# Residual streams packed in SBUF, loaded and stored in two contiguous runs per partition

### What is the reference?

```python
def _layer(x, buf_a, buf_b, h0, p):
    x = x + 0.5 * rmsnorm(swiglu(rmsnorm(x, g_ffn1_pre), w_ffn1_gate, w_ffn1_up, w_ffn1_down), g_ffn1_post)
    m, nba, nbb, hl = mixer(rmsnorm(x, g_mix_pre), buf_a, buf_b, h0, p)   # short conv + RG-LRU branches
    x = x + rmsnorm(m, g_mix_post)
    x = x + 0.5 * rmsnorm(swiglu(rmsnorm(x, g_ffn2_pre), w_ffn2_gate, w_ffn2_up, w_ffn2_down), g_ffn2_post)
    return x, nba, nbb, hl
```

### Which lines change?

The buffer of a stream has its feature blocks one after the other at the stream's own length, without the gap up to 348, as they lie in DRAM. So a part of a load or store is one contiguous run in each partition on both sides. Parts go from four to two (5.5 KB per partition each) except for the first load. The first weight unit is issued once the second part of stream 0 has landed; stream 1 is issued once that unit has landed. The rates by which the scheduler orders the engines change too, and the sample state is fetched while lane 0 is in its second pass over the weights.

```diff
-IO_RATE = 220e3
+IO_RATE = 165e3
...
-                    t_dma["pool"] = max(t_dma["pool"], st) + 0.5 * o.xfer
+                    t_dma["pool"] = max(t_dma["pool"], st) + 0.45 * o.xfer
...
-        xs = sb("xs", [128, 3, KC, NS], F32)
+        xs = sb("xs", [128, 3, KC * NS], F32)
...
+        def xv(sm):
+            return xs[:, sm.xb, 0:KC * sm.n].rearrange("p (k t) -> p k t", k=KC)
...
-        def load_stream(sm, parts=4, extra=()):
-            src = blk(xin, sm.tok0, sm.n)
...
-                dst = xs[:, sm.xb, k0:k1, 0:sm.n]
...
+        def move_stream(sm, parts, out, extra=(), rate=IO_RATE):
             step = KC // parts
             ids = []
             for p_ in range(parts):
+                a, b = p_ * step * sm.n, (p_ + 1) * step * sm.n
+                chip = xs[:, sm.xb, a:b]
+                dram = (yout if out else xin)[:, KC * sm.tok0 + a:KC * sm.tok0 + b]
+                dst, src = (dram, chip) if out else (chip, dram)
+                keys = [R_xs(kc, sm) for kc in range(p_ * step, (p_ + 1) * step)]
+                ids.append(S.dma("sp", f"{'y' if out else 'x'}{sm.xb}p{p_}",
+                                 lambda e, dst=dst, src=src: e.dma_start(out=dst, in_=src), (b - a) * 512,
+                                 reads=keys if out else (), writes=() if out else keys, extra_deps=extra, rate=rate))
             return ids
...
+        def load_stream(sm, parts=2, extra=(), rate=IO_RATE):
+            return move_stream(sm, parts, False, extra, rate)
...
-        def store_stream(sm, parts=4):
...
+        def store_stream(sm, parts=2):
+            out_events.extend(move_stream(sm, parts, True))
...
-        x0 = load_stream(SM[0])
+        x0 = load_stream(SM[0], parts=4, rate=300e3)
         S.dma("sp", "cpar", lambda e: e.dma_start(out=par[:, :], in_=par_d[:, :]), 128 * NPV * 32, writes=["par"])
-        ring_fill(extra=[x0[1]], limit=2)
-        x1 = load_stream(SM[1], extra=[x0[-1]])
+        ring_fill(extra=[x0[1]], limit=1)
+        x1 = load_stream(SM[1], extra=[ring["id"]])
         ring_fill(limit=8)
...
         load_stream(SM[2], extra=[ring["id"]])
-        S.dma("sp", "cst", lambda e: e.dma_start(out=stT[:, :, :], in_=stin.rearrange("p (k t) -> p k t", k=KC)),
-              128 * KC * NST_IN * 4, writes=["stT"])
-        cp(SO[:, :, 0:16], stT[:, :, 16:32], ["stT"], ["SO_a"])
-        cp(SO[:, :, 32:64], stT[:, :, 48:80], ["stT"], ["SO_b"])
...
                 if p0 == 30:
                     norm_stats(SM[2], True)
+                if p0 == 80:
+                    S.dma("sp", "cst", lambda e: e.dma_start(out=stT[:, :, :], in_=stin.rearrange("p (k t) -> p k t", k=KC)),
+                          128 * KC * NST_IN * 4, writes=["stT"])
+                    cp(SO[:, :, 0:16], stT[:, :, 16:32], ["stT"], ["SO_a"])
+                    cp(SO[:, :, 32:64], stT[:, :, 48:80], ["stT"], ["SO_b"])
```

More of the change, by code:

```diff
@@ L207, in op, with dma @@
         return o.idx
-    def dma(self, engname, semkey, fn, nbytes, reads=(), writes=(), extra_deps=()):
+    def dma(self, engname, semkey, fn, nbytes, reads=(), writes=(), extra_deps=(), rate=None):
         deps = self._deps(reads, writes)
@@ L212, in dma @@
         issue = 0.7 if engname == "pool" else 0.1
-        o = Op(len(self.ops), engname, fn, deps, 2.0, "d", semkey=semkey, issue=issue, xfer=nbytes / (DMA_RATE if engname == "pool" else IO_RATE))
+        o = Op(len(self.ops), engname, fn, deps, 2.0, "d", semkey=semkey, issue=issue, xfer=nbytes / (rate or (DMA_RATE if engname == "pool" else IO_RATE)))
         o.qprev = self.last_dma_on_queue.get(engname)
@@ L610, in build_program @@
         S.op("dve", lambda e: e.memset(SO[:, :, 102:104], 0.0), writes=["SO_c"], dur=0.1)
-        def blk(ap, tok0, n):
-            return ap[:, KC * tok0:KC * (tok0 + n)].rearrange("p (k t) -> p k t", k=KC)
-        def load_stream(sm, parts=4, extra=()):
-            src = blk(xin, sm.tok0, sm.n)
+        def xv(sm):
+            return xs[:, sm.xb, 0:KC * sm.n].rearrange("p (k t) -> p k t", k=KC)
+        def move_stream(sm, parts, out, extra=(), rate=IO_RATE):
             step = KC // parts
@@ L619, in load_stream @@
             for p_ in range(parts):
-                k0, k1 = p_ * step, (p_ + 1) * step
-                dst = xs[:, sm.xb, k0:k1, 0:sm.n]
-                key = f"x{sm.xb}p{p_}"
-                ids.append(S.dma("sp", key, lambda e, dst=dst, k0=k0, k1=k1: e.dma_start(out=dst, in_=src[:, k0:k1, :]),
-                                 step * sm.n * 512, writes=[R_xs(kc, sm) for kc in range(k0, k1)], extra_deps=extra))
-            return ids
+                a, b = p_ * step * sm.n, (p_ + 1) * step * sm.n
[6 more added lines that the diff above has]
+                                 reads=keys if out else (), writes=() if out else keys, extra_deps=extra, rate=rate))
+            return ids
+        def load_stream(sm, parts=2, extra=(), rate=IO_RATE):
+            return move_stream(sm, parts, False, extra, rate)
         out_events = []
-        def store_stream(sm, parts=4):
[L630 to L638, removed]
+        def store_stream(sm, parts=2):
+            out_events.extend(move_stream(sm, parts, True))
         ring = {"wp": 0, "live": [], "next": 0, "slot": {}}
@@ L696, in norm_stats @@
                 for kc in range(KC):
-                    add_square(xs[:, sm.xb, kc, 0:n], [R_xs(kc, sm)], sm, kc, rpre[:, l, 0:n], ("rpre", l), 1.0, 2)
+                    add_square(xv(sm)[:, kc, :], [R_xs(kc, sm)], sm, kc, rpre[:, l, 0:n], ("rpre", l), 1.0, 2)
                 rms_finish(sum_squares(sm, Bank()), sm, rpre, "rpre")
@@ L704, in norm_stats @@
                 sq, key = sqb[:, l, qb, 0:n], ("sqb", l, qb)
-                act(sq, xs[:, sm.xb, kc, 0:n], AF.Square, [R_xs(kc, sm)], [key])
+                act(sq, xv(sm)[:, kc, :], AF.Square, [R_xs(kc, sm)], [key])
                 ps = mm_group(bank, n, [ones[:, :]], [sq], reads=[key, "ones"],
@@ L723, in norm_apply @@
             for kc in range(KC):
-                stt(hbf[l][:, kc, 0:n], xs[:, sm.xb, kc, 0:n], pcol(gvi, kc), rv,
+                stt(hbf[l][:, kc, 0:n], xv(sm)[:, kc, :], pcol(gvi, kc), rv,
                     ALU.mult, ALU.mult, [R_xs(kc, sm), key, "par"], [R_h(kc, l)])
@@ L742, in post_norm_residual @@
                 yk = src_res(o2, l) + src_res(o2 + 1, l)
-                xv = xs[:, sm.xb, o2:o2 + 2, 0:n]
+                xr = xv(sm)[:, o2:o2 + 2, :]
                 xk = [R_xs(o2, sm), R_xs(o2 + 1, sm)]
                 tt(yv, yv, rb, ALU.mult, yk + [("rstd", l)], yk)
-                tt(xv, xv, yv, ALU.add, xk + yk, xk)
+                tt(xr, xr, yv, ALU.add, xk + yk, xk)
         def wv(wp, off, kc_n, cols):
```

### What did one profiled run look like?

The page is one execution under the profiler, slowest core; times in us unless marked ns, Lnnn a source line. Parts: engine busy times, 40 slices in busy tenths (PEclk is TensorE's granted clock), DMA queues, the critical chain, the costliest instruction groups (busy, mean ns, idle before and its releaser), DMA issues.

```text
span 1732.5 us, 29809 instructions; the slowest of 8 cores (1720.0 to 1732.5 us)
## 1 busy us (share of the span) xinstructions
PE 1567.2 (90%) x10392; PEld 1019.7 (59%) x10392; DVE 779.6 (45%) x1553; ACT 707.1 (41%) x1351; POOL 127.6 (7%) x245
## 2 busy tenths in 40 slices
PE   1999987999999499998999999938999889999996
PEld 0666554666666266664566666625666456666664
DVE  3221687635423252158873631304214887554214
ACT  2223566526323132246853632203124665455122
POOL 2000000001001100000000100100100000010000
PEclk9999989999999799999999999978999899999998
DMA  9966814759467935681565945692677145675552
GB/s 177 186 97 92 144 25 80 128 110 149 73 107 118 193 82 96 120 145 27 99 115 106 156 75 95 121 165 49 102 134 130 25 89 111 129 126 91 94 93 66
DMA packets 46289, 187.10 MB, mean 108 GB/s; under 512 B 4672, under 2 KB 12992, under 8 KB 38464
## 3 DMA queue, kind: packets, MB, share of 16 engines
q0 software_dynamic: 34704, 167.26, 57.4%
q1 hardware_dynamic: 11440, 17.93, 3.7%
HBM read 343.48 MB, written 8.95 MB: 203 GB/s over the span
## 4 chain that ended last, share of the span: by engine, by line
PE 82%; DMA 9%; ACT 3%; issue 2%; DVE 2%; SPq 0%; DVEq 0%; ACTq 0%; POOLq 0%
PE P L535 82%; DMA xs<-xin 5%; DMA yout<-xs 2%; DMA wring<-wall 2%; ACT sgb L576 1%; ACT L576 1%; DVE sgb L598 1%; DVE hy L584 1%; ACT hy L576 0%; ACT sqf L576 0%; DVE xs L584 0%; ACT big L576 0%; DVE rpre L584 0%; SPq L623 0%; ACT rstd L576 0%
## 5 line engine op out<-in xcount | busy, mean ns | idle before, releaser
L535 PE MATMUL P<-hy,wring 128*128 128x346 bf16 (+3 forms) x7296 | 1131.1, 315 | 35.2 <-ACT sgb L576 14.3
L535 PEld LDWEIGHTS P<-hy,wring 128*128 128x128 bf16 x7296 | 720.5, 99 | 416.0 <-issue 43.0
L535 PE MATMUL P<-big,wring 128*128 128x346 bf16 (+1 forms) x2880 | 445.3, 309 | 0.0
L535 PEld LDWEIGHTS P<-big,wring 128*128 128x128 bf16 x2880 | 279.1, 97 | 146.3
L576 ACT ACTIVATE sgb<-P 128x346 f32<-128x346 f32 (+1 forms) x408 | 182.6, 461 | 426.8 <-PE P L535 370.4
L584 DVE TENSOR_TENSOR big<-P,sgb 128x346 bf16<-128x346 f32 (+1 forms) x264 | 135.2, 518 | 373.0 <-PE P L535 339.8
L659 POOL DMA_DIRECT2D wring<-wall x240 | 126.8, 534 | 1546.4 <-PE P L535 1528.1
L576 ACT ACTIVATE hy<-P,dpar 128x346 f32<-128x346 f32 (+1 forms) x144 | 78.7, 547 | 261.4 <-PE P L535 261.4
L584 DVE TENSOR_TENSOR rstd<-rstd,sqf 128x346 f32<-128x346 f32 (+1 forms) x108 | 56.1, 519 | 228.7 <-ACT sqf L576 228.7
L535 PE MATMUL P<-sqb,ones 128*128 128x346 bf16 (+1 forms) x120 | 30.3, 318 | 104.8 <-DVE sqb L584 104.6
L576 ACT ACT_TABLE_LOAD x65 | 83.4, 1283 | 25.1 <-PE P L535 18.9
(11 more groups left out here) (58 smaller groups left out, 614.5 us busy)
## 6 DMA issues: line engine op xcount, KB each, us to landing
wring<-wall POOLq DMA_DIRECT2D x132, 512.0 KB, 9.0
wring<-wall POOLq DMA_DIRECT2D x60, 1024.0 KB, 9.2
wring<-wall POOLq DMA_DIRECT2D x48, 704.0 KB, 7.8
xs<-xin SPq DMA_DIRECT2D x16, 346.0 KB, 16.2
yout<-xs SPq DMA_DIRECT2D x16, 346.0 KB, 4.3
xs<-xin SPq DMA_DIRECT2D x8, 348.0 KB, 9.1
yout<-xs SPq DMA_DIRECT2D x8, 348.0 KB, 5.8
wrgs<-wrg POOLq DMA_DIRECT2D x1, 512.0 KB, 55.2
```

The lines of the kernel that those rows point to most:

```text
L535: ins = e.matmul(out, lhs_list[k], rhs_list[k], start=(start and k == 0), stop=(stop and k == nk - 1))
```

### What were the times without the change?

| | |
|---|---|
| time, median of 3 | 1735.79 us (1731.98 to 1978.35) |
| profiled execution's own time | 1734.12 us |
| its span, slowest core (0) | 1732.5 us |
| spans of the 8 cores | 1720.0 to 1732.5 us |
| granted TensorE clock, mean of a core | 0.964 to 0.968 |
| TensorE matmul busy | 1567.2 us, 90% |
| VectorE, ScalarE busy | 779.6 us (45%), 707.1 us (41%) |
| GpSimd (weights) queue | 167.26 MB, 57.4% of 16 engines |
| SyncE (x, y, state) queue | 17.93 MB, 3.7% of 16 engines |

### What was predicted before the run?

TensorE, busy for 90% of the span, was taken as the bound. Gains of 15 us at the start and 18 at each of two reloads, less 2 at the end, make 49: from 1735.8 to about 1687 us, range 1660 to 1716.

### Faster or slower?

New time over old: 0.9663, so faster.

The changed kernel takes 0.9663 of the time before, 95% interval 0.9635 to 0.9691: compared runs of 1675.4 and 1676.2 us beside 1732.0 to 1735.8 us of before. (The median over all four of its runs, 1721.7 us, also counts two in which the cores were granted a lower clock; the comparisons leave such runs out.) That is 58 us, 3.4%; 1687 us was predicted, 1660 to 1716 as range.

The account below looks back on a forecast made before the run.

Parts of the forecast that it names:

- The mechanism: At both reloads of x: queues alternate by packet, so 5.5 KB runs raise x from 57 to about 107 GB/s.
- 18 us saved at each of the two gaps: TensorE's two waits while a stream is stored and its buffer reloaded: each was to shrink by 18 us.
- the 2.4 us that the forecast took off at each gap: At each reload, halves leave four squares instead of two after the last landing, costing 2.4 us.
- I count 15 us: Kernel start: lane 0's Ln and Exp go ahead of lane 1's squares, TensorE starts near 18 not 37; 15 us gained.
- The stores' larger last part costs about 2 us: Kernel end: the last part of the stores is larger with halves, a loss of about 2 us.
- worth little by itself: Kernel start: moving the state's 384 KB off the crowded start was given little worth and no time in the sum.
- 15 + 18 + 18 - 2 = 49: Whole kernel: gains at the start and at two reload gaps, less a loss at the end, 49 us in all.
- The rival: At the reloads x keeps 57 GB/s whatever the packet size, each gap grows about 7 us: about 1752 us; slower 0.04.

### Why was the prediction right, and where its terms were off?

The main cause of the measured 58 us is the length of the runs. With the padded buffer put back alone, so that streams of 346 tokens moved in runs of 1.4 KB again, with the same order and the same number of transfers, the kernel took 0.9955 of the time before, where the changed one takes 0.9663; the traces give 16 us of the difference at the first reload of a stream's buffer and 30 at the second, 46 of the 58 us. The rest that kernel keeps: 8 us at the start, from the order of the engines, and some 5 us at the two reloads.

**The mechanism** was forecast from equal packet counts: during a reload of x the weight queue and the x queue completed 1,645 and 1,664 packets, so bytes per packet set the share, and runs of 5.5 KB should raise x from 57 to about 107 GB/s and shorten store and reload from 48 to 27 us. That held. In 18 us within the first reload the queues completed 477 packets of weights and 444 of x and state, which moved at 114 GB/s, and store and reload took 28 us. With the packed buffer alone in the old kernel, so that runs have 2.8 KB, 43% of 177 or 77 GB/s was expected and 76 measured. That the rates fit so closely is partly luck: the shares came out smaller (54% instead of 60%, and 39% instead of 43%) and the totals larger (211 and 199 GB/s instead of 177). Why the totals rose was not tested. The Trainium skill, "DMA: Bandwidth & Descriptors", section "Queues, rings and completion order", says that a DMA engine goes round its queue rows and changes only at the end of a packet. The counts here agree with it at all three lengths of run while both queues have work: besides those above, 1,300 of x beside 1,297 of weights in 40 us with the padded buffer put back (1.4 KB), and 1,152 beside 1,229 in 37 us with the packed buffer alone (2.8 KB).

**"18 us saved at each of the two gaps"** was right at the first, 19.0, and mis-sized at the second, 31.8. The step that failed was to take one price for both. The longer wait before, 36.7 us beside 29.3 (means of the cores), said so; after, the two are 6.4 and 10.0. Three differences of about 5, 3 and 2 us make up the 11 us by which the second wait shrank more.

Store and reload became 26.0 us shorter there (53.1 to 27.1) and 20.6 at the first (48.2 to 27.6): stream 0 has 348 tokens, just the width of the old buffer, so its store already moved in runs of 2.8 KB and took 19.2 us, while that of stream 2, with 346 tokens in runs of 1.4 KB, took 33.9. At the first reload alone VectorE now stands at the copy of the sample state, 3 us. And the 2.4 us that the forecast took off at each gap, for two more squares after the last landing, were lost only at the first: at the second, before, ScalarE already had more than two squares left when the last quarter landed (5.1 us from there to the sum, 5.4 after). The forecast also left out that the slower assumed rate sets TensorE 40 matmuls instead of 4 ahead of the wait: with the old rates put back alone 3.6 and 5.1 us were lost at the two reloads.

**"I count 15 us" at the start** was twice too much: 7.7 us. That the order of ScalarE held the start was right: with nothing but the assumed rate of stream 1's load changed in the old kernel the first matmul with weights came at 17.3 instead of 37.7 us. The step that failed was to take the earlier beginning for a gain, less some waiting for weights. TensorE's order is fixed too, and only 56 matmuls (about 8 us at 0.15 us each) stand ahead of lane 1's sum; that sum came at 38.1 us, no sooner than the 36.5 of before, because stream 1's last part still landed at 32.8 us (34.0 before) and four squares instead of two followed it. What was gained is those 56 matmuls: with nothing but that assumed rate changed in the old kernel, lane 1's sum came at 36.5 us as before and TensorE's 100th matmul 8.1 us sooner. The new sequence of loads even held the start back: with the old issue of the first loads in the changed kernel, stream 1 landed 6 us sooner and the kernel took 1667 us.

**"The stores' larger last part costs about 2 us"** did not come: from the end of the last operation on x to the end of core 0's span it is 3.9 us before and 3.6 after. **"worth little by itself"**, said of moving the sample state's fetch off the start, held for the whole time: with the fetch put back at the start the kernel took 0.9645 of the time before, and the interval overlaps that of the changed kernel. But the move was no gain: the fetch fell behind the first reload in the same queue, and VectorE stood at its copy, about 3 us of TensorE's wait there.

So 15 + 18 + 18 - 2 = 49 became 7.7 + 19.0 + 31.8 = 58.5 (means of the cores): the sum was near because a term too large at the start partly made up for one too small at the second reload; that nearness is luck, while the mechanism at the reloads is not. The rival (x keeps its 57 GB/s whatever the run length) is what the padded buffer shows for short runs, and the runs of 2.8 and 5.5 KB, with 76 and 114 GB/s, refute it.

### What carries over to other kernels?

When two queues are busy at once, compare their packet counts with their bytes in that stretch: where the counts are equal, the one with short runs gets a small share, and a layout that makes its runs longer was worth more here than fewer transfers. Take the counts from a stretch in which neither queue runs empty. Price each stall from its own rows, and look for what makes like stalls differ, such as a width at which a strided copy happens to be contiguous, or what else stands in the same wait. An earlier start is worth only the work that the fixed order lets an engine do before its next wait; read where that wait stands before counting the gain.

### What did the runs show of the hardware that was not expected?

A run went as one packet or nearly so, whatever its length: a store and its reload took 576 packets for 512 runs of 5.5 KB, 1,152 for 1,024 runs of 2.8 KB, and 2,176 for 2,048 runs of 1.4 KB; the surplus is 16 for each transfer. While both queues had work they completed equal counts even with 1.4 KB on one side and 3.6 KB on the other (1,300 to 1,297 in 40 us), and x got 44 GB/s of 163. The queue's own busy time hardly tells the short runs: 19.4% of 50 us, 9.7 us of 16 engines, for 2.83 MB in runs of 1.4 KB, and 8.9 us (35.6% of 25) in runs of 5.5 KB. The equal counts say that the loss lies in the turns that the other queue takes between them; the queue's busy share alone does not show it.
